# The gated-conv products: both column halves of a unit in one column group

**Profiler page.** One profiled execution on the slowest core, in us unless ns is written; L12 is line 12 of the kernel. 1 busy time (PEld: TensorE's weight loads), 2 busy tenths in 40 slices (PEclk: granted clock), 3 DMA queues, 4 the chain that ended last, 5 costly groups with the idle time before them and its releaser, 6 DMA issues.

```text
span 614.9 us, 8990 instructions; the slowest of 8 cores (598.5 to 614.9 us)
## 1 busy us (share of the span) xinstructions
PE 496.4 (81%) x3595; PEld 399.1 (65%) x3595; DVE 346.0 (56%) x613; ACT 260.5 (42%) x435; POOL 110.6 (18%) x115
## 2 busy tenths in 40 slices
PE   6999999999899999999999988989889440342144
PEld 1999877787599999999999824988554230000000
DVE  2885765444786555555555497676623530783156
ACT  4657744445745544444544725365531100220003
POOL 0100000000100000000000013756100175257710
PEclk9898999799999999999999988989969865555557
DMA  7854322133157877868775418555659199859990
GB/s 236 271 160 179 115 91 69 43 120 113 35 172 240 305 273 244 267 242 287 257 255 197 141 34 296 219 185 170 220 220 343 27 323 337 271 170 326 324 394 24
DMA packets 35467, 125.95 MB, mean 205 GB/s; under 512 B 4226, under 2 KB 5122, under 8 KB 35298
## 3 DMA queue, kind: packets, MB, share of 16 engines
q1 hardware_dynamic: 25778, 91.14, 43.8%
q0 software_dynamic: 9216, 33.56, 16.1%
q10 hardware_dynamic: 432, 0.69, 0.3%
HBM read 125.24 MB, written 0.13 MB: 204 GB/s over the span
## 4 chain that ended last, share of the span: by engine, by line
PE 62%; DVE 13%; issue 10%; another core or an unknown queue 8%; ACT 3%; DMA 2%; POOL 1%; SPq 0%; DVEq 0%; ACTq 0%; POOLq 0%
PE ps L443 13%; PE ps L445 13%; PE ps L444 13%; PE ps L762 3%; DVE spare L1930 2%; PE ps L631 2%; DVE DEEP L1930 2%; DMA raw<-in_w_in 2%; PE ps L486 1%; DVE plain L1710 1%; PE ps L487 1%; PE ps L617 1%; DVE W L1440 1%; PE ps L600 1%
## 5 line engine op out<-in xcount | busy, mean ns | idle before, releaser
L1440 DVE TENSOR_TENSOR W<-raw,W 128x1024 fp32r<-128x1024 f32 x102 | 125.0, 1230 | 96.2 <-ACT W L1058 96.0
L1058 ACT ACTIVATE W<-raw 128x1024 fp32r<-128x1024 f32 x105 | 110.0, 1054 | 90.6 <-PE ps L445 67.1
L443 PE MATMUL ps<-XH,W 128*128 128x256 f32 (+1 forms) x360 | 105.3, 293 | 0.0
L444 PE MATMUL ps<-XL,W 128*128 128x256 f32 (+1 forms) x360 | 103.8, 288 | 0.0
L445 PE MATMUL ps<-XH,W 128*128 128x256 f32 (+1 forms) x360 | 103.4, 287 | 0.0
L1029 PE MATMUL ps<-DEEP,X 128*32 128x512 f32 x96 | 22.4, 980 | 67.1 <-DVE X L1946 52.3
L443 PE MATMUL ps<-F1H,W 128*128 128x256 f32 x256 | 72.1, 282 | 0.1
L445 PE MATMUL ps<-F1H,W 128*128 128x256 f32 x256 | 71.9, 281 | 0.0
L444 PE MATMUL ps<-F1L,W 128*128 128x256 f32 x256 | 71.9, 281 | 0.0
L443 PEld LDWEIGHTS ps<-XH,W 128*128 128x128 f32 x360 | 69.8, 194 | 0.8 <-issue 0.5
L444 PEld LDWEIGHTS ps<-XL,W 128*128 128x128 f32 x360 | 69.8, 194 | 0.5 <-issue 0.5
(11 more groups left out here) (345 smaller groups left out, 990.2 us busy)
## 6 DMA issues: line engine op xcount, KB each, us to landing
raw<-in_w_ff SPq DMA_DIRECT2D x64, 512.0 KB, 5.2
DEEP<-in_w_own SPq DMA_DIRECT2D x41, 512.0 KB, 7.3
raw<-in_w_in SPq DMA_DIRECT2D x17, 512.0 KB, 6.7
raw<-in_w_xb SPq DMA_DIRECT2D x12, 512.0 KB, 4.1
raw<-in_w_out SPq DMA_DIRECT2D x8, 512.0 KB, 3.3
raw<-in_w_own SPq DMA_DIRECT2D x8, 512.0 KB, 7.1
EARLY<-in_w_own SPq DMA_DIRECT2D x7, 512.0 KB, 7.3
spare<-in_w_own SPq DMA_DIRECT2D x6, 512.0 KB, 5.2
```

The source lines that it names most:

```text
L443: e.matmul(out, wh, xh, start=first, stop=False, skip_group_check=shared)
L444: e.matmul(out, wh, xl, start=False, stop=False, skip_group_check=shared)
L1058: e.activation(parts_at(u)[0], source(u), ACT.Copy).then_inc(s["hi"], 1)
L1440: e.tensor_tensor(low_, source(u), high_, ALU.subtract).then_inc(s["lo"], 1)
```

**Old kernel.**

| what | value |
|---|---|
| time, median of 3 runs | 615.94 us (614.39 to 618.79) |
| time of the profiled execution | 616.65 us |
| its span on the slowest core (core 5) | 614.9 us |
| spans of the cores | 598.5 to 614.9 us |
| TensorE busy (PE) | 496.4 us, 81% |
| VectorE busy (DVE) | 346.0 us, 56% |
| ScalarE busy (ACT) | 260.5 us, 42% |
| share of the chain that ended last | PE 62%, DVE 13%, issue 10% |

**Reference program.**

```python
def conformer_conv(u, conv_w, conv_b, ln_g, ln_b):
    a, g = jnp.split(u, 2, axis=-1)          # u: columns of rmsnorm(h) @ w_in, 1024 + 1024
    h = causal_depthwise_conv(a * jax.nn.sigmoid(g), conv_w, conv_b)   # 31 taps
    ...
    return jax.nn.silu(hn).astype(u.dtype)
```

**Patch.**

`tiled_unit` is replaced for the gated-conv products by `glu_unit`, which writes both column halves of a unit to PSUM rows 0 to 63 and sums all eight units there. The copies and the fold then handle 64 rows where they had 128; the fold's matrix is cut to its first identity.

```diff
-                    t = e.matmul(out if src is GFOLD else wide(out), src[:, 128 * m:128 * m + 128], sum_parts,
+                    k = GLU_ROWS if src is GFOLD else 128
+                    t = e.matmul(out if src is GFOLD else wide(out), src[0:k, 128 * m:128 * m + 128], sum_parts[0:k],
                                  start=True, stop=True)
...
+            def glu_unit(half, c):
+
+                u = O_GLU + 8 * half + c
+                weights_own(u)
+                for r in range(2):
+                    t = e.matmul(ps[((6, 7), (0, 1))[half][r]][0:GLU_ROWS, :], XG[:, c, 0:GLU_ROWS],
+                                 ring(u)[:, 512 * r:512 * r + 512], start=c == 0, stop=c == 7)
+                t.then_inc(s["own"], 1)
+
             e.wait_ge(s["window"], 4)
             for c in range(8):
-                tiled_unit(O_GLU + c, (6, 7), XG[:, c, 0:GLU_ROWS], c, 8)
+                glu_unit(0, c)
             for c in range(8):
-                tiled_unit(O_GLU + 8 + c, (0, 1), XG[:, c, 0:GLU_ROWS], c, 8)
+                glu_unit(1, c)
                 if c == 3:
                     tile_sum(5, SQ2, 6, 1, SEQ)
...
-                e.activation(dst[:, 0:512], ps[bank][:, :], ACT.Copy).then_inc(s["fo_a"], 1)
+                k = GLU_ROWS if n < 2 else 128
+                e.activation(dst[0:k, 0:512], ps[bank][0:k, :], ACT.Copy).then_inc(s["fo_a"], 1)
...
-                e.tensor_copy(dst[:, 512:1024], ps[bank][:, :]).then_inc(s["fo_v"], 1)
+                k = GLU_ROWS if n < 2 else 128
+                e.tensor_copy(dst[0:k, 512:1024], ps[bank][0:k, :]).then_inc(s["fo_v"], 1)
```

**Outcome.** Slower: a run takes 2.4% more time than it did.

The changed kernel takes 628.68 us (median), beside 614.18 us for the kernel before in the same comparison: a ratio of 1.0245 (95% interval 1.0201 to 1.0289), so 2.0 to 2.9% slower. The profiled execution took 630.02 us, with 628.2 us on its slowest core, core 7; the median of the eight spans went from 607.0 to 616.7 us.

What follows compares the result with a forecast made beforehand. The prediction took TensorE to bound the kernel where the change acts. 13.8 us for the units, less 0.9 (pause), 0.8 (clock) and 1 (transfers), made 11.1, added to 615.9: 627 us, between 622 and 631.

Steps and rivals of the forecast that it cites:

- 16 units at 0.86 us, 13.8 us on the path: Gated-conv products: with both halves in one column group, each of 16 units takes 1.72 us, 0.86 more; 13.8 us in all.
- 0.86 us of it vanishes in the pause ahead of the fold: Behind the thirteenth gated-conv unit: the longer unit fills 0.86 us of TensorE's 1.62 us wait for the fold.
- The clock behind the pause: Last twelve gated-conv records: a shorter pause may keep the granted clock up, saving up to 1.6 us; 0.8 counted.
- Later stages shift as a whole and transfers give back 1 us: Behind the gated-conv products: later stages mostly wait for TensorE and move along; weight transfers running ahead may return 1 us.
- The sum: Whole kernel: 13.8 - 0.9 - 0.8 - 1 = 11.1 us, added to 615.9, gives 627 us.
- The case that the prediction called the strongest against it: Later stages, set by transfers and vector work, swallow nearly all 13 us: about 618 us; chance 0.04 for within 1%.

**Why the prediction was right in its main step and off in two terms.**

The main cause of the slowdown is that the two column halves of a unit no longer share the array. Before, two weight loads came together every 0.43 us and a unit took 0.86 us; with one column group one load comes every 0.43 us and a unit takes 1.72 us. On core 0 the first twelve units went from 12.13 to 22.44 us, +10.31, which is 12 x 0.86. Call the stage the time from the first of these products to the first product of the next projection. With the second half alone put back into the other group, and the single sum per bank and the 64-row copies and fold kept, a core whose clock was low only at the start needed 19.7 us for the stage, where the changed kernel needs 32.1 with the same clock, and the kernel took 631.53 us beside 632.62 us for the kernel before and 642.89 us for the changed one (medians, on one chip). For two groups the sharing is worth a factor of 1.72 / 0.86 = 2.0.

Point by point:

- **16 units at 0.86 us, 13.8 us on the path.** Right: the price per unit was met to the hundredth where nothing else moved. On two cores with equal clock, stage and next projection took 23.59 us before and 36.44 us after: +12.85, the 13.8 less the 0.9 of the next point.
- **0.86 us of it vanishes in the pause ahead of the fold.** Right: the stretch from the sum over columns to the fold took 3.35 us both times, with the pause down from 1.61 to 0.76 us.
- **The clock behind the pause, counted as 0.8 of a possible 1.6 us.** The direction was right; the term holds as a mean over the cores and for no single one. With pauses of 1.4 to 1.6 us the clock fell to its lower level, 0.50, in 20 of 24 cores (the kernel before and two profiles with the groups shared again); with pauses of 0.2 to 0.8 us in 4 of 40 (the changed kernel three times, the kernel before with one extra product in the pause, and the changed kernel with all first halves ahead of all second halves, in two groups). On core 0, where the clock fell before and not after, the last three units and the fold got 1.4 + 0.26 = 1.7 us back. In the two profiles compared, the clock fell on six of eight cores before and on two after, so the mean is about 0.85 us; the slowest core after was one of the two and got nothing there.
- **Later stages shift as a whole and transfers give back 1 us.** The shift was right, the gift of 1 us was not there: from the next projection to the query products seven of eight cores took 102.2 us before, and six of eight 101.8 to 103.4 us after. With equal time at the lower clock (10.2 us) it was 100.7 us on one core before and 101.8 us on four after, 0.86 of them in the next projection, as said below; so transfers that ran ahead gave back nothing that shows. The case that the prediction called the strongest against it, later stages that swallow nearly all of the 13 us, did not come.
- **The sum.** 11.1 us were predicted (13.8 - 0.9 - 0.8 - 1) and the medians differ by 14.5 us (12.3 to 17.7 us by the interval of the ratio, 1.0201 to 1.0289, on 614.18), while the stage itself costs 10.4, or 11.2 with the 0.86 us that the next projection takes longer: its first product starts beside the stage's last ones, so that by the definition above the stage ends too early. The time, 628.68 us, lies in the range partly by luck: the stage cost about 1 us less than the 13.8 - 0.9 - 0.8 = 12.1 us counted for it, and the slowest core lost more than the stage. In the profiled executions the slowest core spent 23.9 us at the lower clock between the next projection and the query products, where the slowest core before spent 13.7, with a stretch at a mean clock of 0.53 that the prediction had no term for; that part took 5.3 us longer, 0.86 of them the next projection's. An earlier start of the stage on that core, 3.3 us, which the prediction had no term for either, offset part of it; the median of the eight spans grew by 9.7 us only. Such a stretch also appeared on a core of the kernel with the array shared again, so the part of the 14.5 us above the stage is attributed for the profiled pair alone, and open for the average.

**What to carry to other kernels.**

When a product uses 64 columns of the array, as here, put the two products that come next to each other in different column groups: the pair then costs what one costs (0.43 us for two records here). Where a fold exists anyway the extra partial sums cost next to nothing: it took 1.93 us with two sums and 1.92 us with one, at the full clock. One need not alternate the sums: one group per column half gives the same sharing with one sum per bank (two loads every 0.43 us). When pricing a slower stage, also subtract the pauses that it fills, and look at the granted clock behind each of them, core by core: with 0.9 us less of a pause, 1.7 us more came back on core 0, whose clock then stayed up. And end a stage where its last product is done: the next one's first product can start before that, here by 0.8 us.

**What the runs showed that was not expected.**

Products of different column groups started out of the order of the program. With all first halves ahead of all second halves, the seven units from one buffer make 14 records in the first pass, yet 16 records from that buffer started before the pass's eighth unit did at 362.46 us: two belong to the second pass. The same shows in the changed kernel: on core 0 a first product of the next projection, in the other group, starts at 387.05 us, ahead of the stage's last record at 387.47 us. With the passes in that order, stage and next projection took 32.7 us, where the changed kernel took 36.4.

A third level of the granted clock, beside 1.00 and 0.50, showed on the chips of the experiments: 0.81 for long stretches. In one profile of the kernel with the filled pause four cores had it and needed about 115.5 us from the next projection to the query products, where the four cores at 1.00 needed about 100.6. Two cores of one die there, 0 and then 2:

```profile
380.00:400.00 20.00, 20.00 (x147) 19.70 (x146) 10.77 (x23) 6.57 (x12) 11.02 (x15) 0.81 0.71 253
380.00:400.00 20.00, 18.43 (x150) 17.93 (x149) 16.81 (x31) 9.94 (x19) 13.33 (x15) 1.00 0.50 181
```

On that chip it showed in the profiles of kernels with the array shared (8 and 4 of 8 cores) and not in those of the changed kernel or of the one with the passes apart; on another chip it showed in both kinds. In the profile of the filled pause the four cores at 0.81 were 0, 1, 4 and 5, two of each die, so the level did not take a whole die there. Why the changed kernel and the one with the passes apart showed none of it on the first of these chips was not tried.
